# Moving the x tile of the first pair ahead of the cumulative sums in the opening of a two-block transformer kernel

## The chip, the cores and the metric

The kernel runs on one core of a Trainium2 chip. The metric is device time in microseconds (us) for one execution of the whole program. Engine names are those of the profile: PE is TensorE (PEld its weight loads), DVE is VectorE, ACT is ScalarE, POOL is GpSimd, SP is SyncE, and ACTq and SPq are the DMA issues of ScalarE and SyncE.

## The reference

One sequence of 512 tokens with 1024 features goes through two blocks. The first block has attention next to a state-space mixer (SSD), and then an MLP; the second has a gated recurrence and latent attention. Only the start of the SSD mixer matters here:

```
h = rms_norm(x, norm1_w) * (1 + scale1) + shift1
q, k, v, xBC, z, dt_raw, gates = split(h @ w_in)
xBC = silu(depthwise_conv_centred(xBC, conv_w, conv_b))      # 5 taps along the tokens
dt  = softplus(dt_raw + dt_bias);  a = dt * (-exp(A_log))
A_cs = cumsum(a, within chunks of 128 tokens)
y = ssd_chunked(xs * dt, a, B, C)    # exp of differences of A_cs, products with B, C and xs
y = rms_norm((y + D * xs) * silu(z), ssd_norm_w)
```

## The kernel before

Everything is held with features on the 128 partitions and 512 tokens along the free axis. A matmul against weights is a "tile": 128 output features, eight blocks of 128 input features. Each block is three matmuls of 128x512, high times high, high times low and low times high part (`split_mm`, L1153 to L1155), so a full tile is 24 matmuls. The weights come as a stream of slabs of four blocks, in the order in which TensorE uses the tiles: SyncE loads a slab (`w_raw`, L504), ScalarE rounds it (`w_hi`, L639, called from `hi_upto`), GpSimd makes the remainder (`w_lo`, L595), and TensorE waits for the latter. `tile_in(name)` on ScalarE first brings the rounding six slabs ahead of the tile and then waits for the tile itself. The tile x of pair 0 reads slabs 6 and 7, z of pair 0 slabs 8 and 9. The call `first_tap(("xs", 0))` rounds slabs 11 and 12 on its way, `z_act(0)` slabs 13 and 14.

The mixer's 32 heads go in 16 pairs, in a loop over `i`. The order of work on each engine is written out by hand. Ahead of the loop stands the opening: TensorE makes the tiles dt, B, C, then the cumulative sums (`by_chunk` L1348, rows in `YP` L1352, totals in `STF` L1353), then x and z of pair 0. The sums wait for `a_ready`, the end of a long softplus on VectorE (`log1p`, up to L1939).

A convolution has three steps. Its first tap is made by ScalarE for B, C and x of pair 0 (`first_tap`, L727) and by VectorE for all later tiles (L1897); VectorE adds four more taps (`conv_taps`, L1904); ScalarE takes the tanh (`conv_act`, L700), VectorE the last product of the SiLU (`conv_silu`, L1917). B and x share the buffer `t[0]`, so that the first tap of x waits for `conv_silu` of B.

ScalarE, once `cs_done` says that the sums are there, copies their rows (L735), writes them to a scratch in DRAM (L738), takes the exponential of the totals (`decB`, L736, which needs another function table), and then the tanh of B and of C. The decay `wdec` (L742) and `load_cs(0)` (L746), the DMA that reads the rows back for every partition (`cs_rows`), come next.

VectorE, after its taps for B and C, does `conv_silu(B)`, then `csT` (L1946), `dtw` (L1949, sets `tot_e`), `lnCs` (L1952), `conv_silu(C)`, `conv_taps(x)`, `wS` (L1956), `conv_silu(x)`, `z_gate(0)` (L1923).

The loop of pair 0 begins on TensorE with the transposes of x (L1376), which wait for `conv_silu(x)`; then B's transposes, the product of B and C, the x tile of pair 1, the states, two more tiles, and the product with M (L1417), which waits for VectorE's `M` (L2021).

Of the kernel before, what the change touches and what calls it, by code (L numbers as in the profile page):

```python
# [277 lines left out]
def build(nc, d):  # L278

    with ExitStack() as ctx:  # L280
# [185 lines left out]
        def wait_evac(eng, name):  # L466
            b, used = BANK_OF[name]
            eng.wait_ge(evac[b], used + 1)

        def gb(name):  # L470
            return bank[BANK_OF[name][0]]
# [155 lines left out]
        def _(act):  # L627
# [14 lines left out]
            def tile_in(name):  # L642
                hi_upto(slab_of(name) + AHEAD)
                wait_tile(act, name)
# [49 lines left out]
            def conv_act(name):  # L694
                q = CONV_AT[name]
                tile_in(name)
                wait_evac(act, name)
                if q >= 2:
                    act.wait_ge(conv_done, q - 1)
                A(t[2 + q % 2][:, :], t[q % 2][:, :], ACT.Tanh).then_inc(conv_th, 1)  # L700
# [21 lines left out]
            def first_tap(name):  # L722
                q, i = CONV_AT[name], CONV_CH[name]
                tile_in(name)
                if q >= 2:
                    act.wait_ge(conv_done, q - 1)
                A(t[q % 2][:, :], gb(name)[:, :], ACT.Identity, scale=cwh[:, 2 * 24 + i:2 * 24 + i + 1],  # L727
                  bias=cwh[:, 5 * 24 + i:5 * 24 + i + 1]).then_inc(tap_done, 1)
# [9 lines left out]
            act.dma_start(d["cs"], csF).then_inc(cs_dram, 16)  # L738
            conv_act(("B", 0))
            conv_act(("C", 0))  # L740
            act.wait_ge(tot_e, 1)
            A(wS[:, :, :], dtw[:, :, :], ACT.Exp).then_inc(wdec, 1)  # L742

            def load_cs(i):
                src = d["cs"].rearrange("(d h) n -> d h n", d=2)[:, 2 * i:2 * i + 2, :]
                act.dma_start(csB[:, :, :].rearrange("p (d h) n -> p d h n", d=2),  # L746
                              src.partition_broadcast(P)).then_inc(csb_in, 16)

            act.wait_ge(cs_dram, 16)
            load_cs(0)  # L750
            first_tap(("xs", 0))
            conv_act(("xs", 0))
            z_act(0)

# [245 lines left out]
            for (kind, n), (kind1, _) in zip(RNN_STEPS, RNN_STEPS[1:] + [("end", 0)]):  # L1000
                if kind == "xb":
                    conv_first(n)
                    if n >= RNN_HALF + RNN_LAG:
                        gate_hi(n - RNN_HALF - RNN_LAG)
                    if n < RNN_LAG:
                        conv_hi(n)
                elif kind == "gates":
                    gates(n)
                    if n + RNN_LAG < RT:
                        conv_hi(n + RNN_LAG)  # L1010
                    if n in ROOTS_AT:
                        roots(*ROOTS_AT[n])
                else:
                    gate_tanh(n)
                    if n >= RNN_HALF:
                        hi_upto(slab_of(RNN_AHEAD[n - RNN_HALF]) + AHEAD)
                    if kind1 != "xb":
                        gate_hi(n)
# [113 lines left out]
        def _(pe):  # L1132
            mm = nc.tensor.matmul

            def start(name):

                b, used = BANK_OF[name]
                if used:
                    pe.wait_ge(evac[b], used)
                elif b == 2:  # L1140
                    pe.wait_ge(ck_x, CKT + CQT)

            def weights(name):

                _, at, blocks = TILES[name]
                for n in range(at, at + blocks):
                    if n == at or n % BPS == 0:
                        pe.wait_ge(lo_done, n // BPS + 1)
                    yield n // BPS % RING, (n % BPS) * P

            def split_mm(out, lh, ll, rh, rl, first, last):

                mm(out, lh, rh, start=first, stop=False)  # L1153
                mm(out, lh, rl, start=False, stop=False)  # L1154
                return mm(out, ll, rh, start=False, stop=last)  # L1155

            def feature_tile(name, hi, lo, ready=None, mid=None):

                start(name)
                blocks = TILES[name][2]  # L1160
                for k, (b, o) in enumerate(weights(name)):
                    if ready:
                        pe.wait_ge(*(ready(k) if callable(ready) else (ready[0], ready[1] + k + 1)))
                    ins = split_mm(gb(name)[:, :], whi[b][:, o:o + P], wlo[b][:, o:o + P], hi(k), lo(k), k == 0,
                                   k == blocks - 1)
                    if mid and k == blocks // 2 - 1:
                        mid()
                ins.then_inc(gemm_done, 1)
# [171 lines left out]
            ins.then_inc(dt_turned, 1)  # L1340
            feature_tile(("B", 0), in_a, in_a_lo)
            feature_tile(("C", 0), in_a, in_a_lo)

            pe.wait_ge(a_ready, 1)
            by_chunk = STB[:, 0:NCH * R2].rearrange("p (c r) -> p c r", c=NCH)
# [6 lines left out]
                    mm(YP[r, c * P:(c + 1) * P], aT[:, c, r], tri, start=True, stop=True)  # L1352
            ins = mm(STF[:, 0:NCH * R2], ones, aT[:, :, :].rearrange("p c r -> p (c r)"), start=True, stop=True)  # L1353
            ins.then_inc(cs_done, 1)
            feature_tile(("xs", 0), in_a, in_a_lo)
            feature_tile(("z", 0), in_a, in_a_lo)

            pe.wait_ge(decb, 1)
# [385 lines left out]
        def _(ve):  # L1744
# [216 lines left out]
            def so_evac(name):  # L1961
                _, g, m = name
                wait_tile(ve, name)
                if g == 0:
                    inc_evac(V.tensor_copy(xF[:, m, :], gb(name)[:, :]), name)
                else:
                    inc_evac(V.tensor_tensor(xF[:, m, :], xF[:, m, :], gb(name)[:, :], ALU.add), name)
# [682 lines left out]
```

## Time and profile before

| What | Value |
|---|---|
| Median of 3 runs | 1624.05 us (1623.69 to 1625.41) |
| The profiled execution | 1623.27 us |
| Its span | 1621.5 us |
| PE busy | 1578.2 us, 97% of the span |
| DVE busy | 985.5 us, 61% |
| ACT busy | 761.4 us, 47% |
| POOL busy | 793.4 us, 49% |
| Mean granted clock of TensorE | 0.992 |

A span runs from the first to the last instruction; the execution's own time is 1.77 us longer. TensorE's matmuls are pipelined, so that a matmul is shown with 0.39 us but the next begins 0.227 us after it. Times in a timeline are counted from the start of the span. PEclk is the granted share of TensorE's full clock of 2.4 GHz; 0.50 is 1.2 GHz.

### The profile page before, as it was taken

How to read it: one execution, taken by the hardware profiler on the slowest of the kernel's cores; microseconds unless marked ns; L12 is line 12 of the kernel's file. 1: busy time of each engine (PE TensorE's matmuls, PEld its weight loads, DVE VectorE, ACT ScalarE, POOL GpSimd, SP SyncE). 2: the span in 40 equal slices, each digit the busy share in tenths (PEclk: the TensorE clock that was granted, in tenths of full speed). 3: DMA queues.
4: the chain of work that ended last, by engine and by line, in shares of the span. 5: the costliest groups of instructions: out<-in, count | busy, mean ns of one | idle time of the engine just before them, and what ended most of it. 6: DMA issues, size and time to landing. Idle time of an engine off the chain costs nothing. (4 is left out here: it accounts for less than half of the span.)

```text
span 1621.5 us, 23646 instructions
## 1 busy us (share of the span) xinstructions
PE 1578.2 (97%) x8181; PEld 1294.4 (80%) x8181; DVE 985.5 (61%) x1315; ACT 761.4 (47%) x1388; POOL 793.4 (49%) x578
## 2 busy tenths in 40 slices
PE   8899999999999999999999999999999999999997
PEld 5778888888788789887778888888888778777876
DVE  4798888888449797587351311212278875557562
ACT  4675676676533644323342333324467646433432
POOL 1555666566646410256744444544644557334433
PEclk9999999999999999999999999999999999999998
DMA  8434434433322200467423333333332333222202
GB/s 315 122 123 124 130 111 118 137 115 114 110 80 77 59 27 1 143 234 248 154 78 103 93 99 96 98 98 91 98 91 78 94 104 103 68 63 52 66 23 88
DMA packets 76389, 171.29 MB, mean 106 GB/s; under 512 B 8256, under 2 KB 8640, under 8 KB 72832
## 3 DMA queue, kind: packets, MB, share of 16 engines
q1 hardware_dynamic: 68976, 133.09, 28.5%
q10 hardware_dynamic: 7312, 36.83, 6.5%
q8 instruction: 66, 1.08, 0.3%
q14 instruction: 35, 0.29, 0.1%
HBM read 167.67 MB, written 2.23 MB: 105 GB/s over the span
## 5 line engine op out<-in xcount | busy, mean ns | idle before, releaser
L595 POOL TENSOR_TENSOR w_lo<-w_raw,w_hi 128x512 fp32r<-128x512 f32 x457 | 663.7, 1473 | 597.6 <-ACT w_hi L639 597.0
L1153 PE MATMUL bank<-a_hi,w_hi 128*128 128x512 f32 x1040 | 415.1, 399 | 7.1 <-DVE a_lo L1796 2.5
L1155 PE MATMUL bank<-a_hi,w_lo 128*128 128x512 f32 x1040 | 406.7, 391 | 0.0
L1154 PE MATMUL bank<-a_lo,w_hi 128*128 128x512 f32 x1040 | 406.2, 391 | 0.0
L639 ACT ACTIVATE w_hi<-w_raw 128x512 fp32r<-128x512 f32 x457 | 263.2, 620 | 146.3 <-PE bank L1155 128.7
L1153 PE MATMUL bank<-b_hi,w_hi 128*128 128x512 f32 x600 | 237.0, 395 | 2.0 <-DVE gate_silu L2296 2.0
L1153 PEld LDWEIGHTS bank<-a_hi,w_hi 128*128 128x128 f32 x1040 | 196.2, 189 | 52.4 <-issue 7.7
L1155 PE MATMUL bank<-b_hi,w_lo 128*128 128x512 f32 x600 | 234.5, 391 | 0.0
L1154 PE MATMUL bank<-b_lo,w_hi 128*128 128x512 f32 x600 | 234.3, 390 | 0.0
L1155 PEld LDWEIGHTS bank<-a_hi,w_lo 128*128 128x128 f32 x1040 | 196.1, 189 | 42.3
L1154 PEld LDWEIGHTS bank<-a_lo,w_hi 128*128 128x128 f32 x1040 | 196.4, 189 | 41.5 <-issue 1.9
L1153 PEld LDWEIGHTS bank<-b_hi,w_hi 128*128 128x128 f32 x600 | 113.1, 189 | 26.9 <-DVE gate_silu L2296 3.8
L1155 PEld LDWEIGHTS bank<-b_hi,w_lo 128*128 128x128 f32 x600 | 113.0, 188 | 24.4
L1154 PEld LDWEIGHTS bank<-b_lo,w_hi 128*128 128x128 f32 x600 | 113.0, 188 | 22.8
L2229 DVE SCALAR_TENSOR_TENSOR x_stream<-bank,small,x_stream 128x512 f32<-128x512 f32 x32 | 24.0, 751 | 140.4 <-PE bank L1155 140.4
L2222 DVE TENSOR_TENSOR tmp<-tmp 128x512 f32<-128x512 f32 x32 | 23.5, 735 | 119.3 <-ACT tmp L926 119.3
L777 ACT ACTIVATE M<-cs_rows,log_dt_minus_cs 128x128 f32<-128x128 f32 x256 | 76.5, 389 | 0.0
L536 POOL TENSOR_TENSOR square_sum<-square_sum,sq 128x512 f32<-128x512 f32 x31 | 45.3, 1460 | 62.9 <-ACT sq L651 62.9
L1904 DVE SCALAR_TENSOR_TENSOR tmp<-bank,small,tmp 128x510 f32<-128x510 f32 (+1 forms) x96 | 71.9, 750 | 4.8 <-ACT tmp L727 1.5
L926 ACT ACTIVATE tmp<-bank 128x512 f32<-128x512 f32 x32 | 19.1, 597 | 98.8 <-PE bank L1155 98.8
L1990 DVE TENSOR_TENSOR C_decayed<-C_decayed,C_feat 128x2048 f32<-128x2048 f32 x16 | 50.3, 3142 | 17.7 <-ACT C_decayed L768 17.7
L1480 PEld LDWEIGHTS bank<-v_and_ones,probs 128*128 128x128 f32 x512 | 60.3, 192 | 0.8
(352 smaller groups left out, 2419.5 us busy)
## 6 DMA issues: line engine op xcount, KB each, us to landing
w_raw<-ws SPq DMA_DIRECT2D x457, 256.0 KB, 2.7
cs_rows<-cs_scratch ACTq DMA_DIRECT2D x16, 1024.0 KB, 5.2
ada_piece<-ada ACTq DMA_DIRECT2D x16, 1024.0 KB, 5.0
ada_piece<-ada SPq DMA_DIRECT2D x8, 1024.0 KB, 17.8
x_stream<-x SPq DMA_DIRECT2D x2, 1024.0 KB, 8.1
x_stream<-x ACTq DMA_DIRECT2D x1, 2048.0 KB, 8.8
out<-x_stream SPq DMA_DIRECT2D x8, 256.0 KB, 2.1
rope_table<-rope ACTq DMA_DIRECT2D x1, 512.0 KB, 4.3
```

The lines of the kernel that those rows point to most:

```text
L536: nc.gpsimd.tensor_tensor(sq_sum[:, :], first[:, :], sq[n % 2][:, :], ALU.add).then_inc(sq_added, 1)
L595: nc.gpsimd.tensor_tensor(wlo[b][:, :], raw[n % RAW_RING][:, :], r32(whi[b][:, :]), ALU.subtract)\
L639: A(whi[n % RING][:, :], raw[n % RAW_RING][:, :], ACT.Copy).then_inc(hi_done, 1)
L777: ins = A(Dm[:, r, w], csB[:, r, w], ACT.Identity, bias=lnCs[:, c, h:h + 1])
L1153: mm(out, lh, rh, start=first, stop=False)
L1154: mm(out, lh, rl, start=False, stop=False)
L1155: return mm(out, ll, rh, start=False, stop=last)
L1480: ins = mm(OQ[h % 2][:, i * W:(i + 1) * W], PT[:, c, i * P:(i + 1) * P], vv[:, c, h // 4, :], start=(c == 0 and i == 0), stop=(c == NCH - ...
L1904: ins = V.scalar_tensor_tensor(out[:, o], src[:, s], cwh[:, j * 24 + i:j * 24 + i + 1], out[:, o], ALU.mult, ALU.add)
L1990: V.tensor_tensor(Ex[:, :, :], Ex[:, :, :], CF[g % 2][:, None, :].broadcast_to([P, 4, SEQ]), ALU.mult)\
L2222: v(V.tensor_tensor(full[:, :], r[:, :], r[:, :], ALU.mult))
L2229: inc_evac(V.scalar_tensor_tensor(xF[:, m, :], gb(name)[:, :], modc[:, 5 * KT + m:5 * KT + m + 1], xF[:, m, :], ALU.mult, ALU.add), name)
```

## The change

On TensorE the x tile of pair 0 goes from behind the cumulative sums to ahead of them, so that the order is dt, B, C, x, sums, z. On ScalarE the call `first_tap(("xs", 0))`, with the two slab roundings that it issues, goes from behind `load_cs(0)` to ahead of `wdec`, `cs_dram`'s wait and `load_cs(0)`. The order of VectorE, GpSimd and SyncE, and the order of the weights in the stream, stay as they are. No instruction is added or taken away.

```
@@ scalar @@
             act.dma_start(d["cs"], csF).then_inc(cs_dram, 16)
             conv_act(("B", 0))
             conv_act(("C", 0))
+            first_tap(("xs", 0))
             act.wait_ge(tot_e, 1)
             A(wS[:, :, :], dtw[:, :, :], ACT.Exp).then_inc(wdec, 1)
...
             act.wait_ge(cs_dram, 16)
             load_cs(0)
-            first_tap(("xs", 0))
             conv_act(("xs", 0))
             z_act(0)
@@ tensor @@
             feature_tile(("B", 0), in_a, in_a_lo)
             feature_tile(("C", 0), in_a, in_a_lo)
+            feature_tile(("xs", 0), in_a, in_a_lo)
 
             pe.wait_ge(a_ready, 1)
...
             ins.then_inc(cs_done, 1)
-            feature_tile(("xs", 0), in_a, in_a_lo)
             feature_tile(("z", 0), in_a, in_a_lo)
```

## Rows read from the trace of the kernel before

**Rows 1.** Timeline of PE around the sums: start us, us, engine, line, operation, count, [idle before].
```profile
53.29 0.39 PE L1155 MATMUL bank<-a_hi,w_lo 128*128 128x512 f32 x1
56.59 0.71 PE L1348 MATMUL bank<-a,consts 128*128 128x128 f32 x4 [2.92 <-DVE a L1939]
...
58.23 0.70 PE L1353 MATMUL bank<-a,consts 128*128 128x256 f32 x2
58.58 0.58 PE L1153 MATMUL bank<-a_hi,w_hi 128*128 128x512 f32 x1
```

**Rows 2.** Timeline of PE at the start and end of pair 0.
```profile
69.44 0.39 PE L1155 MATMUL bank<-a_hi,w_lo 128*128 128x512 f32 x1
71.13 0.63 PE L1376 MATMUL bank<-consts,x_feat 128*128 128x128 f32 x4 [1.31 <-DVE x_feat L1917]
...
90.76 0.44 PE L1417 MATMUL bank<-M,X_tok 128*64 128x128 f32 x4
```

**Rows 3.** Timeline of ACT and ACTq behind the sums.
```profile
58.97 0.59 ACT L735 ACTIVATE M<-bank 64x512 f32<-64x512 f32 x1 [2.31 <-PE bank L1353]
...
61.16 0.62 ACT L700 ACTIVATE tmp<-tmp 128x512 f32<-128x512 f32 x1
62.66 0.63 ACT L700 ACTIVATE tmp<-tmp 128x512 f32<-128x512 f32 x1 [0.88 <-DVE tmp L1904]
...
64.00 0.41 ACTq L746 DMA_DIRECT2D cs_rows<-cs_scratch  x1
64.51 1.15 ACT L639 ACTIVATE w_hi<-w_raw 128x512 fp32r<-128x512 f32 x2
65.57 0.76 ACT L727 ACTIVATE tmp<-bank,small 128x512 f32<-128x512 f32 x1
69.55 0.63 ACT L700 ACTIVATE tmp<-tmp 128x512 f32<-128x512 f32 x1 [3.22 <-issue]
...
72.73 1.91 ACT L768 ACTIVATE C_decayed<-cs_rows 128x2048 f32<-128x2048 f32 x1
```

**Rows 4.** Timeline of DVE behind the taps of B and C.
```profile
62.48 0.68 DVE L1917 SCALAR_TENSOR_TENSOR B_feat<-tmp 128x512 f32<-128x512 f32 x1
...
63.87 0.42 DVE L1952 TENSOR_TENSOR log_dt_minus_cs<-cs,dt_work 128x256 f32<-128x256 f32 x1
64.21 0.68 DVE L1917 SCALAR_TENSOR_TENSOR C_feat<-tmp 128x512 f32<-128x512 f32 x1
66.36 3.10 DVE L1904 SCALAR_TENSOR_TENSOR tmp<-bank,small,tmp 128x510 f32<-128x510 f32 x4 [1.48 <-ACT tmp L727]
...
70.29 0.69 DVE L1917 SCALAR_TENSOR_TENSOR x_feat<-tmp 128x512 f32<-128x512 f32 x1 [0.49 <-ACT tmp L700]
```

**Rows 5.** Timeline of POOL, the remainders of the weight slabs.
```profile
45.66 6.71 POOL L595 TENSOR_TENSOR w_lo<-w_raw,w_hi 128x512 fp32r<-128x512 f32 x5 [0.29 <-ACT w_hi L639]
65.22 2.54 POOL L595 TENSOR_TENSOR w_lo<-w_raw,w_hi 128x512 fp32r<-128x512 f32 x2 [12.84 <-ACT w_hi L639]
...
84.55 6.47 POOL L595 TENSOR_TENSOR w_lo<-w_raw,w_hi 128x512 fp32r<-128x512 f32 x4 [2.97 <-ACT w_hi L639]
```

**Rows 6.** Timeline of DVE later in pair 0.
```profile
86.96 1.22 DVE L2021 TENSOR_TENSOR M<-M,bank 128x1024 f32<-128x1024 f32 x1
88.10 1.78 DVE L1917 SCALAR_TENSOR_TENSOR x_feat<-tmp 128x512 f32<-128x512 f32 x1
```

**Rows 7.** DMA issues of 30 to 120 us: queue, count, KB each, median us to landing.
```profile
cs_rows<-cs_scratch ACTq DMA_DIRECT2D x3, 1024.0 KB, 5.3
```

**Rows 8.** Stretches of 1 us: busy us of PE, PEld, DVE, ACT, POOL, then PEclk, DMA share, GB/s.
```profile
14.00:15.00 1.00, 0.67 (x8) 0.46 (x12) 0.84 (x2) 0.67 (x3) 0.00 (x0) 0.53 1.01 426
...
17.00:18.00 1.00, 1.00 (x8) 0.63 (x5) 0.00 (x0) 0.00 (x0) 0.00 (x0) 0.76 0.97 410
...
55.00:56.00 1.00, 0.00 (x0) 0.00 (x0) 0.93 (x3) 0.80 (x1) 0.00 (x0) 1.00 0.00 0
```

**Rows 9.** Timeline of PE at the first fall of the clock.
```profile
14.33 1.94 PE L1263 MATMUL bank<-ada_piece,small 128*32 128x256 f32 x16 [2.46 <-DMA ada_piece<-ada]
```

More of the change, by code:

```diff
@@ L740, in _ @@
             conv_act(("C", 0))
+            first_tap(("xs", 0))
             act.wait_ge(tot_e, 1)
@@ L750, in _ @@
             load_cs(0)
-            first_tap(("xs", 0))
             conv_act(("xs", 0))
@@ L1342, in _ @@
             feature_tile(("C", 0), in_a, in_a_lo)
+            feature_tile(("xs", 0), in_a, in_a_lo)
             pe.wait_ge(a_ready, 1)
@@ L1354, in _ @@
             ins.then_inc(cs_done, 1)
-            feature_tile(("xs", 0), in_a, in_a_lo)
             feature_tile(("z", 0), in_a, in_a_lo)
```

## The prediction, made before the changed kernel ran

> **What bounds the kernel now.** I read the page first: TensorE is busy for 97% of the span, so that time can only be won or lost where TensorE stands idle or runs at a lower clock. The waits of PE in the stretch of the opening, and then its timeline, show two holes there. After the C tile TensorE is idle for 2.92 us until VectorE has finished the softplus [rows 1]. After the z tile it is idle for 1.31 us until VectorE's SiLU of x is done [rows 2]. Then I read the timelines of ScalarE, VectorE and GpSimd between these two holes [rows 3 to 5], because they say what the second hole hangs on, and last the 1 us stretches with the granted clock [rows 8].
>
> What the reader is to see in them is which chain ends last before the transposes of x at 71.13. Backwards: the SiLU of x on VectorE at 70.29, the tanh at 69.55, the taps of x at 66.36, ScalarE's first tap at 65.57, the two slab roundings at 64.51 [rows 3, 4]. From the SiLU of B at 62.48 on, VectorE had 1.48 us to spare before the taps of x [rows 4].
>
> **The change on TensorE.** The x tile can begin where the C tile ends: the C tile's last matmul starts at 53.29, so x starts at 53.52. Its weights are ready: slabs 6 to 10 are the five remainders that end at 52.37 [rows 5]. Its 24 matmuls at 0.227 us take 5.44 us, to 58.96. By then VectorE's `a` has long been there (TensorE used it at 56.59), so the sums go without a wait. They took 1.99 us until the next tile's start and 2.34 us until their last result (58.93) [rows 1]. So the z tile starts at 60.95, where before it started at 58.58 + 5.44 = 64.02; its last matmul starts at 66.37 in place of 69.44 [rows 2]. Up to here TensorE is 3.1 us ahead: the hole of 2.92 us is filled. Its bank holds B's result, which VectorE's taps, unmoved, have read by 59.5, 1.4 us before z starts.
>
> But the sums themselves come later: `cs_done` at 58.96 + 2.34 = 61.30 against 58.93, that is 2.37 us. Everything that is queued behind it on ScalarE moves with it.
>
> **The change on ScalarE.** The copy of the sums' rows moves from 58.97 to 61.34 and the tanh of B from 61.16 to 63.53, ending at 64.15 [rows 3]. The tanh of C waited for VectorE's taps before (62.66); now it follows at once, some 0.5 us behind the tanh of B, at 64.05. Next is now the moved tap, with its two slab roundings ahead of it: they start at 64.58, practically where they did (64.51), so that the first tap runs at 65.64 against 65.57 [rows 3]. That is the gain that the second edit leaves: it makes up the time that the first edit costs ScalarE, no more.
>
> Behind the tap stand `wdec` and the issue of `load_cs(0)`, which goes from 64.00 to about 66.3. The load lands 5.3 us later [rows 7], at 71.6; its reader ran at 72.73 [rows 3], and is later in the new order. So the load costs nothing, with 1.1 us of cover at the least. If the cover were gone (a landing 1.1 us later than the median), ScalarE's exponential would be late, and behind it M; M was ready at 88.18 [rows 6] and TensorE took it at 90.76 [rows 2], another 2.6 us. The write of the rows is issued 2.4 us later as well, and is read over 4 us after it, as before. SyncE's and GpSimd's queues keep their order, and the roundings that they wait for keep their time.
>
> **What VectorE makes of it.** VectorE's own order isn't changed. The SiLU of B must wait for its tanh: 64.15 plus the 0.11 us that lie between tanh and SiLU of x [rows 3, 4] is 64.26, against 62.48. From there the old distances give `lnCs` at 65.65 and the SiLU of C at 65.99, ending at 66.67 [rows 4]. The taps of x would then start 0.3 us later than before, now behind VectorE's own queue and no longer behind ScalarE.
>
> This takes the durations of a free VectorE. GpSimd's two remainders began 0.71 us after the roundings, at 65.22, and last 2.54 us [rows 3, 5]; in the new order they fill 65.29 to 67.83. Before, the SiLU of C was over at 64.89, ahead of them. Now `lnCs` and the SiLU of C fall right into them. The same SiLU form takes 0.68 us with GpSimd quiet [rows 4] and 1.78 us at 88.10 [rows 6], inside a run of four such remainders [rows 5]: 1.10 us more. If GpSimd's two instructions hold the two of VectorE one after the other, the SiLU of C ends 0.68 us after 67.83, at 68.5. The taps start there: 2.1 us later than before. The bounds are 0.3 us (no collision), 1.4 us (one of the two pays 1.10) and 2.5 us (both pay it in full). I take 2.1, for the four remainders of 84.55 are the same kind of work with the same inputs. From the taps on the old distances hold (taps, tanh, SiLU, transposes: 4.77 us), so TensorE's transposes of x start at 73.2 in place of 71.13.
>
> The Trainium skill (GPSIMD Engine Reference, Specifications) says that GpSimd's SBUF interfaces are shared with VectorE and that instructions with two SBUF inputs contend. By it `csT`, `dtw` and the taps, which read PSUM, would go free and `lnCs` and the SiLU of C would pay; with its 2.1 us in place of the undisturbed 0.3 us the sum is 1.8 us higher. The row of the slow SiLU agrees.
>
> **The clock.** TensorE's second hole grows: from about 66.8 to 73.2 is 6.4 us, in place of 1.31. The granted clock is 1.00 at 55 us, in the middle of the 2.92 us hole, and after it; but at 14 us, after a hole of 2.46 us behind a run of small matmuls, it fell to 0.50, that is from 2.4 to 1.2 GHz, and stayed there to about 17.5 us [rows 8, 9]. So two holes of nearly one size went both ways, and the new one is over twice as long as either. I expect a fall, at nine in ten. Its price from the rows is 3.4 us at half speed, 1.7 us of work. The bounds are nothing (it stays up), and 2.5 us if the low stretch behind the restart is half as long again. It counts in full: from 71.13 to 90.76 TensorE had no wait in pair 0, and VectorE's taps of the next x wait for TensorE.
>
> The Trainium skill (TensorE: Matmul & The Clock Gate, What's actually happening) calls the throttled clock the default, which only activity lifts. By it the fall is certain in a hole of 6.4 us and the sum is 2.1 + 1.7 = 3.8 us; by the 2.92 us hole alone it would be 2.1 us. The row at 14 us is on the page's side.
>
> **The sum.** VectorE's chain +2.1 us, clock +1.7 us, the load and the weights 0. The 2.92 us that are won at the softplus are inside the first term: they were spent in the second hole. Later work doesn't take the delay up, as each pair's exponentials wait for the pair before (the product with M of pair 0, at 90.76, is what all of pair 1 follows from). On the profiled execution 1623.27 + 3.8 = 1627.1; the median of the runs is 0.78 us above it, so 1624.05 + 3.8 = 1627.8.
>
> **The rivals.**
> 1. Collision, but no fall of the clock: +2.1, 1626.2. For it speaks the 2.92 us hole at full clock; against it the length of the new one. Chance 0.10.
> 2. Fall of the clock, but no collision (GpSimd starts late, or VectorE slips through): +0.3 + 1.7 = +2.0, 1626.1. It needs VectorE some 0.7 us earlier against GpSimd. The hole is 4.6 us. Chance 0.12.
> 3. Neither: +0.3, 1624.4; the change does nothing but move the hole. Chance 0.04.
> 4. The other side: the sums' rows are later by less than I make it, and VectorE's 1.48 us of idle time before the taps of x close. The point where it turns is a delay of `cs_done` of 2.06 us (then the SiLU of C ends at 66.36); with a delay under 0.6 us all of the 1.48 us are won: 1622.6. Against it: the x tile's 5.44 us less the 2.92 + 0.17 us of the hole are plain arithmetic. Chance 0.04.
>
> **The numbers.** My forecast, collision and fall, has 0.68, and 0.02 are left for what I don't see. A measurement of this kernel can tell about 0.2%, 3.25 us, from no change. The forecast's own range is 1626.3 to 1629.2 (collision 1.4 to 2.5, clock 0.8 to 2.5), and 3.25 us lie inside it: about three quarters of its chance lie above. With the rest that gives slower 0.54, the same 0.44 (the remainder of the forecast and all four rivals), faster 0.02, since even the fourth rival stays within 0.2%. The range 1625.4 to 1629.2 leaves out the third and the fourth rival and the tails.
>
> **What would show it.** In the profile after: TensorE goes from the C tile to x without a hole; `cs_done`'s copy on ScalarE at about 61.3; the first tap of x at 65.6; `lnCs` and the SiLU of C longer than 0.42 and 0.68 us, beside two remainders on GpSimd; taps of x at 68.5; the transposes at 73.2; PEclk at 0.5 for some 3 us from there; everything later shifted by a constant. The prediction is wrong if VectorE's two instructions keep their short durations, if PEclk stays at 1.00, or if a later wait of TensorE shrinks and takes the delay up.

## The result, and the profile after

The changed kernel is slower: median 1626.81 us (31 runs, 1624.58 to 1630.34) against 1623.69 us of the kernel before (31 runs, 1621.07 to 1627.91). The ratio is 1.0021, with a 95% interval of 1.0016 to 1.0027, that is 3.4 us (2.6 to 4.4); the two medians by themselves are 3.1 us apart. The prediction had 1627.8 us, 3.8 us more than the 1624.05 us that it started from.

The profiled execution took 1627.35 us, its span 1625.5 us, 4.0 us more than the profiled one before. First the page: TensorE's busy time, 1578.8 us, is 0.6 us more than before; it is the idle time and the clock that changed.

```profile
span 1625.5 us, 23646 instructions
...
PE 1578.8 (97%) x8181; PEld 1296.7 (80%) x8181; DVE 986.6 (61%) x1315; ACT 760.7 (47%) x1388; POOL 793.7 (49%) x578
```

The waits of PE from 40 to 112 us (who waited for whom: us in total, times, longest):

```profile
PE bank L1376 <- DVE x_feat L1917: 6.4, 1, 6.4
PE bank L1417 <- DVE M L2021: 1.8, 1, 1.8
PE bank L1339 <- ACT M L714: 0.7, 1, 0.7
```

The wait of the sums for the softplus is gone, and the wait of the transposes is 6.4 us where it was 1.3 [rows 2]. TensorE's timeline around them:

```profile
59.55 0.61 PE L1349 MATMUL bank<-a,consts 128*128 128x128 f32 x4
60.08 1.07 PE L1353 MATMUL bank<-consts,a 128*32 128x128 f32 x16
61.08 0.70 PE L1354 MATMUL bank<-a,consts 128*128 128x256 f32 x2
61.43 0.58 PE L1153 MATMUL bank<-a_hi,w_hi 128*128 128x512 f32 x1
...
66.88 0.39 PE L1155 MATMUL bank<-a_hi,w_lo 128*128 128x512 f32 x1
73.66 1.09 PE L1376 MATMUL bank<-consts,x_feat 128*128 128x128 f32 x4 [6.39 <-DVE x_feat L1917]
74.54 1.06 PE L1385 MATMUL bank<-consts,B_feat 128*128 128x128 f32 x4
75.39 1.70 PE L1389 MATMUL bank<-C_feat,B_feat 128*128 128x128 f32 x8
76.84 0.47 PE L1153 MATMUL bank<-a_hi,w_hi 128*128 128x512 f32 x1
```

ScalarE behind the sums, to be held against [rows 3]:

```profile
61.81 0.59 ACT L735 ACTIVATE M<-bank 64x512 f32<-64x512 f32 x1 [4.56 <-PE bank L1354]
...
64.00 1.14 ACT L700 ACTIVATE tmp<-tmp 128x512 f32<-128x512 f32 x2
65.04 1.14 ACT L639 ACTIVATE w_hi<-w_raw 128x512 fp32r<-128x512 f32 x2
66.08 0.77 ACT L727 ACTIVATE tmp<-bank,small 128x512 f32<-128x512 f32 x1
66.18 0.41 ACTq L747 DMA_DIRECT2D cs_rows<-cs_scratch  x1
```

VectorE and then GpSimd in the same stretch, to be held against [rows 4, 5]:

```profile
56.71 0.42 DVE L1939 SCALAR_TENSOR_TENSOR a<-dt,dt_bias_and_A_log 128x256 f32<-128x256 f32 x1
...
64.66 0.69 DVE L1917 SCALAR_TENSOR_TENSOR B_feat<-tmp 128x512 f32<-128x512 f32 x1 [1.50 <-ACT tmp L700]
...
66.06 1.26 DVE L1952 TENSOR_TENSOR log_dt_minus_cs<-cs,dt_work 128x256 f32<-128x256 f32 x1
67.24 1.75 DVE L1917 SCALAR_TENSOR_TENSOR C_feat<-tmp 128x512 f32<-128x512 f32 x1
68.91 3.09 DVE L1904 SCALAR_TENSOR_TENSOR tmp<-bank,small,tmp 128x510 f32<-128x510 f32 x4
```

```profile
65.74 2.69 POOL L595 TENSOR_TENSOR w_lo<-w_raw,w_hi 128x512 fp32r<-128x512 f32 x2 [12.77 <-ACT w_hi L639]
```

`lnCs` takes 1.26 us and the SiLU of C 1.75 us, beside GpSimd's two remainders, where they took 0.42 and 0.68 us ahead of them. Last the granted clock, in stretches of 1 us (the third number from the end is PEclk):

```profile
69.00:70.00 1.00, 0.00 (x0) 0.00 (x0) 0.96 (x2) 0.00 (x0) 0.00 (x0) 0.95 0.65 197
70.00:71.00 1.00, 0.00 (x0) 0.00 (x0) 0.96 (x2) 0.00 (x0) 0.00 (x0) 0.50 0.93 354
...
75.00:76.00 1.00, 1.00 (x6) 1.00 (x5) 1.00 (x2) 0.36 (x1) 0.87 (x1) 0.50 0.30 25
76.00:77.00 1.00, 1.00 (x8) 1.00 (x7) 0.15 (x1) 1.00 (x2) 0.00 (x0) 0.64 0.75 231
```

It fell to 0.50 (1.2 GHz) at the end of the stretch from 69 us, in the middle of the hole, and was back at full only in the stretch from 76 us: some 6.8 us at half clock, of which 3.8 us lie in the hole and 3.1 us behind the restart at 73.66. The transposes, B's transposes and the product of B and C took 3.18 us from first start to the start of the tile behind them, against 1.71 us.

**Distances from one point.** Executions differ by some us in the opening ahead of all this: the softplus's last instruction starts at 56.12 us in the profile of before and at 56.71 us in that of after, though nothing ahead of it was changed. So in all that follows I count from the start of VectorE's last softplus instruction (`a`, L1939 before). "Clock price" is the distance from the transposes to the product with M, less the 19.63 us that it has before; a fall ahead of the transposes, as in e2 and e6, is not in it.

| Kernel | sums' rows on ACT | lnCs, us | SiLU of C, us | taps of x | transposes | product with M | clock price |
|---|---|---|---|---|---|---|---|
| before | 2.85 | 0.42 | 0.68 | 10.24 | 15.01 | 34.64 | 0 |
| after | 5.10 | 1.26 | 1.75 | 12.20 | 16.95 | 38.03 | 1.45 |
| e1 tile only | 5.08 | 0.41 | 0.69 | 11.81 | 16.58 | 38.11 | 1.90 |
| e2 tap only | 3.48 | 0.41 | 1.78 | 10.71 | 15.48 | 35.07 | 0 |
| e3 hole filled | 5.10 | 1.26 | 1.75 | 12.20 | 16.95 | 36.55 | 0 |
| e4 late roundings | 5.10 | 0.41 | 0.69 | 10.28 | 15.04 | 36.29 | 1.62 |
| e5 e3 and e4 | 5.10 | 0.41 | 0.68 | 10.27 | 15.60 | 35.20 | 0 |
| e6 before, early tap | 3.59 | 0.42 | 0.69 | 10.74 | 15.50 | 35.10 | 0 |
| e7 split tile | 2.85 | 0.41 | 0.69 | 8.69 | 13.45 | 33.07 | 0 |
| e8 e6, clock kept | 2.85 | 0.41 | 0.69 | 9.16 | 13.92 | 33.52 | 0 |
| e9 e7, clock kept | 2.85 | 0.41 | 0.68 | 8.69 | 13.45 | 33.07 | 0 |
| e10 SiLU of C later | 2.85 | 0.42 | 1.08 | 8.09 | 14.45 | 34.08 | 0 |

Behind pair 0 the shift stays constant. The last pair's transposes are at 411.08 us before and 415.06 after, the first of the eight last instructions of VectorE at 1613.47 and 1617.53: 3.98 and 4.06 us later, of which 0.59 us come from ahead of the softplus and 3.39 us from the stretch of the change.

**What the distances leave out.** Ahead of `a` and behind the product with M the kernels do the same work, yet the profiles differ there. The next table has how long the granted clock was at 0.50 in the opening (added up from stretches of 1 us, 2 to 50 us), where `a` starts, how long the clock was at 0.50 between 430 and 450 us, and the time from the product with M to the end of the span.

| Profile | half clock in the opening, us | start of `a` | half clock at 430 to 450, us | product with M to the end |
|---|---|---|---|---|
| before | 3.4 | 56.12 | 3.4 | 1530.7 |
| after | 3.4 | 56.71 | 3.4 | 1530.8 |
| e1 | 0 | 54.95 | 3.4 | 1531.7 |
| e2 | 0 | 55.52 | 0 | 1529.4 |
| e3 | 0 | 55.45 | 3.4 | 1530.6 |
| e4 | 0 | 54.88 | 0 | 1529.0 |
| e5 | 6.8 | 57.88 | 0 | 1529.2 |
| e6 | 6.8 | 57.93 | 0 | 1529.3 |
| e7 | 0 | 55.91 | 3.4 | 1530.8 |
| e8 | 0 | 55.33 | 3.4 | 1530.9 |
| e9 | 10.2 | 59.76 | 0 | 1529.0 |
| e10 | 0 | 56.05 | 3.4 | 1530.9 |

The rest of the execution takes 1530.6 to 1530.9 us with the fall at 430 to 450 us and 1529.0 to 1529.4 us without it, whatever the edit (e1 has its other falls elsewhere: none near 748 us, where the other eleven have 3.4 us, and 10.2 in place of 6.8 us at 810 to 830 us). So nothing that is won or lost in the stretch of the change is given back behind it, and the clock also falls, in some executions and not in others, in places that no edit touched. Much of the spread of the runs goes with it. Of the runs of before beside the experiments, those with a mean granted clock of 0.991 have a median of 1624.6 us (12 runs), with 0.992 1623.4 us (42), with 0.993 1621.9 us (41). A thousandth of the clock's mean is 3.2 us at half clock, or some 1.6 us of work.

### The profile page after: what moved, and what is told of

Read it like the earlier page. It is cut to its first block and busy times, and to the rows that moved or that the text cites. A ratio compares the mean times of both kernels' runs of the same rounds, so it can differ in the third digit from the quotient of the medians.

```text
span 1625.5 us, 23646 instructions
## 1 busy us (share of the span) xinstructions
PE 1578.8 (97%) x8181; PEld 1296.7 (80%) x8181; DVE 986.6 (61%) x1315; ACT 760.7 (47%) x1388; POOL 793.7 (49%) x578
## 3 DMA queue, kind: packets, MB, share of 16 engines
q8 instruction: 66, 1.08, 0.3%
```

## The experiments

The theory is that three things add up: the sums, and ScalarE's chain behind them, come later and use up VectorE's spare time; VectorE's two instructions meet GpSimd's remainders; and TensorE restarts at half clock. The rivals are that one of the last two costs nothing (TensorE or VectorE waits anyway), and that the hole at the softplus is worth something by itself.

| Kernel | median, us (runs) | before beside it, us (runs) | ratio | 95% interval |
|---|---|---|---|---|
| e1 | 1625.67 (11) | 1623.55 (33) | 1.0011 | 1.0002 to 1.0020 |
| e2 | 1623.27 (11) | 1623.55 (33) | 0.9999 | 0.9990 to 1.0008 |
| e3 | 1624.34 (11) | 1623.55 (33) | 1.0005 | 0.9996 to 1.0014 |
| e4 | 1623.84 (11) | 1623.55 (33) | 1.0003 | 0.9994 to 1.0012 |
| e5 | 1623.20 (11) | 1622.81 (27) | 1.0001 | 0.9992 to 1.0010 |
| e6 | 1623.44 (11) | 1622.81 (27) | 0.9999 | 0.9990 to 1.0008 |
| e7 | 1622.38 (11) | 1622.81 (27) | 0.9996 | 0.9987 to 1.0005 |
| e8 | 1621.86 (12) | 1623.07 (23) | 0.9994 | 0.9984 to 1.0004 |
| e9 | 1621.77 (11) | 1623.07 (23) | 0.9993 | 0.9984 to 1.0002 |
| e10 | 1623.62 (11) | 1623.07 (15) | 1.0003 | 0.9994 to 1.0012 |

The intervals are some 1.5 us to each side, as large as the effects, so that the terms are read from the distances above, one profile for each kernel, and the medians say whether they are contradicted. They show two things by themselves: the whole intervals of e3, e4 and e5 lie below that of the changed kernel (1.0016 to 1.0027), so that each of these edits makes it faster; and none of e2 to e10 is told from before.

### e1: only the tile is moved

```
             feature_tile(("C", 0), in_a, in_a_lo)
+            feature_tile(("xs", 0), in_a, in_a_lo)
...
             ins.then_inc(cs_done, 1)
-            feature_tile(("xs", 0), in_a, in_a_lo)
```

> Only TensorE's edit: x tile ahead of the sums; ScalarE's first tap stays behind load_cs. The theory (the sums come 2.4 us later, and VectorE pays 1.9 us for lnCs and the SiLU of C beside GpSimd's two remainders) expects that the roundings are issued behind load_cs, at about 66.7 on the changed kernel's time axis, so that the remainders begin after the SiLU of C: lnCs back to 0.42 us, the SiLU of C back to 0.68 us, but the tap on ScalarE later (about 67.8 to 68.5). Taps of x at about 68.6 in place of 68.9: 0.3 us better than the changed kernel, +3.1 us against before, the clock still falling. A rival (the second edit is what saves time) expects it over 1 us slower than the changed kernel.

VectorE's three instructions and GpSimd's remainders in its timeline:

```profile
64.28 0.41 DVE L1952 TENSOR_TENSOR log_dt_minus_cs<-cs,dt_work 128x256 f32<-128x256 f32 x1
64.61 0.69 DVE L1917 SCALAR_TENSOR_TENSOR C_feat<-tmp 128x512 f32<-128x512 f32 x1
66.76 3.10 DVE L1904 SCALAR_TENSOR_TENSOR tmp<-bank,small,tmp 128x510 f32<-128x510 f32 x4 [1.47 <-ACT tmp L727]
```

```profile
65.62 2.49 POOL L595 TENSOR_TENSOR w_lo<-w_raw,w_hi 128x512 fp32r<-128x512 f32 x2 [14.42 <-ACT w_hi L639]
```

With the roundings behind the load, the remainders start after the SiLU of C, and both short durations are back. The transposes are 0.37 us earlier than in the changed kernel, as expected, though ScalarE's tap is 1.65 us later. Here ScalarE's tap is what VectorE's taps wait for (1.47 us), and they start 1.57 us later than before. So the second edit brought nothing in all: the earlier tap by itself is worth 1.53 us at the taps of x (11.81 here, 10.28 in e4 below), but it took the roundings along, and with them the collision, which took 1.92 us back. The clock fell here too and cost 1.90 in place of 1.45 us, so that the product with M is no earlier than in the changed kernel. The median is 2.1 us above before, less than the expected 3.1; its interval (0.3 to 3.2 us) holds both, and just misses the 3.47 us of the profile's distances.

### e2: only the tap is moved

```
             conv_act(("C", 0))
+            first_tap(("xs", 0))
             act.wait_ge(tot_e, 1)
...
             load_cs(0)
-            first_tap(("xs", 0))
```

> Only ScalarE's edit: the sums are not delayed, the first tap of x and its two roundings go ahead of wdec. The theory expects the tap about 1.2 us earlier than before, but the remainders of GpSimd then begin at about 64 and catch lnCs or the SiLU of C (one or both at 1.2 and 1.8 us), so that the taps of x start within 0.5 us of before: time within 0.5 us of before, clock at full speed. The rival (no collision) expects -1.4 us against before.

The time is the expected one, within 0.3 us of before, and the SiLU of C takes 1.78 us beside the remainders, which start 7.77 us behind `a`. But the clock is not at full speed. The sums and the first products of the x tile in TensorE's timeline, and the stretch in between:

```profile
55.99 0.71 PE L1348 MATMUL bank<-a,consts 128*128 128x128 f32 x4 [2.92 <-DVE a L1939]
56.63 1.18 PE L1352 MATMUL bank<-consts,a 128*32 128x128 f32 x16
...
59.19 0.63 PE L1154 MATMUL bank<-a_lo,w_hi 128*128 128x512 f32 x1
59.62 0.63 PE L1155 MATMUL bank<-a_hi,w_lo 128*128 128x512 f32 x1
```

```profile
57.00:58.00 1.00, 1.00 (x15) 0.69 (x10) 0.96 (x2) 0.00 (x0) 0.00 (x0) 0.72 0.00 0
58.00:59.00 1.00, 1.00 (x3) 0.82 (x4) 0.96 (x3) 0.00 (x0) 0.00 (x0) 0.50 0.00 0
```

Behind the same hole of 2.92 us as in the profile of before, where the clock stayed up [rows 1, 8], it fell here, some 1.5 us after TensorE had started on the sums again: a matmul of 128x512 starts every 0.43 us in place of 0.227. ScalarE's tap then waited 1.69 us for the x tile, and VectorE's taps started when it was done. So this run does not show the collision alone.

### e3: the hole filled with idle matmuls

Nothing reads the results of the 32 matmuls; the transposes overwrite them in their bank.

```
             feature_tile(("z", 0), in_a, in_a_lo)
+            for _ in range(32):
+                mm(XT[:, 0:3 * P], identb, cstb[:, :], start=True, stop=True)
```

> The changed kernel with 32 idle matmuls (bf16, 128x384, into a free bank) behind the z tile, about 5.4 us that fill most of the 6.4 us hole. The theory expects no fall of the clock: the transposes start where they did in the changed kernel, the first tile of pair 0's loop 1.5 us earlier relative to them, total 1.5 us below the changed kernel, +1.9 us against before. The rival (the 1.5 us at low clock are covered by VectorE's work anyway) expects no difference from the changed kernel.

TensorE's timeline:

```profile
65.85 5.37 PE L1358 MATMUL bank<-consts_bf 128*128 128x384 bf16 x32
...
72.40 0.63 PE L1378 MATMUL bank<-consts,x_feat 128*128 128x128 f32 x4 [1.18 <-DVE x_feat L1919]
72.86 0.60 PE L1387 MATMUL bank<-consts,B_feat 128*128 128x128 f32 x4
73.30 1.06 PE L1391 MATMUL bank<-C_feat,B_feat 128*128 128x128 f32 x8
```

The transposes start exactly where they did in the changed kernel, 16.95 us behind `a`, but take 0.63 in place of 1.09 us, and the product with M comes 1.48 us earlier. That is the clock's price in this profile, all of it on the path; the rival is out. Against before 1.91 us are left (median +0.8 us, interval -0.6 to +2.3).

### e4: the tap early, its roundings late

```
             def first_tap(name):
                 q, i = CONV_AT[name], CONV_CH[name]
-                tile_in(name)
+                if name[0] == "xs":
+                    wait_tile(act, name)
+                else:
+                    tile_in(name)
...
             load_cs(0)
+            hi_upto(slab_of(("xs", 0)) + AHEAD)
```

> The changed kernel with the first tap ahead of wdec but without its two slab roundings, which go behind load_cs. The theory expects GpSimd's remainders to begin at about 67.2 in place of 65.7, lnCs 0.42 and SiLU of C 0.68 us, the taps of x at 67.0 in place of 68.9: 1.8 us below the changed kernel if the clock still falls in a hole of some 4.6 us, so about +1.8 us against before; if the clock stays up there, +0.3 us. The rival (lnCs and SiLU are slow for another reason, such as PSUM reads) expects the same durations as in the changed kernel and the same time.

VectorE's and GpSimd's timelines:

```profile
64.22 0.41 DVE L1956 TENSOR_TENSOR log_dt_minus_cs<-cs,dt_work 128x256 f32<-128x256 f32 x1
64.56 0.69 DVE L1921 SCALAR_TENSOR_TENSOR C_feat<-tmp 128x512 f32<-128x512 f32 x1
65.16 3.10 DVE L1908 SCALAR_TENSOR_TENSOR tmp<-bank,small,tmp 128x510 f32<-128x510 f32 x4
```

```profile
65.57 2.49 POOL L595 TENSOR_TENSOR w_lo<-w_raw,w_hi 128x512 fp32r<-128x512 f32 x2 [14.43 <-ACT w_hi L639]
```

The remainders begin behind the two instructions. ScalarE's tap is 0.64 us earlier too (8.73 us behind `a` in place of 9.37), but in neither kernel do the taps of x wait for it: they follow the SiLU of C. They start 10.28 us behind `a` in place of 12.20: 1.92 us less, of which the two instructions' excess is 0.84 + 1.07 = 1.91. The four taps, which read PSUM, run beside the remainders at their old 3.10 us. So the collision costs 1.91 us. The delay of the sums reaches the taps of x with 0.04 us as long as ScalarE's tap is early; with the tap behind the load it was 1.57 us (e1). The hole is 4.49 us here; the clock fell 0.4 us behind its end and cost 1.62 us. The median is 0.3 us above before, less than the 1.65 us of the profile, and inside its interval.

### e5: both mends

The edits of e3 and e4 together.

> The changed kernel with both mends: 32 idle matmuls behind the z tile and the two slab roundings behind load_cs. The theory (delay of the sums 2.4 us of which 0.3 us reaches TensorE, collision 1.7 to 1.9 us, clock 1.5 us) expects nothing but the 0.3 us to be left: within 0.5 us of before, transposes of x about 0.3 us later than before. The idle matmuls last 5.4 us and the hole only 4.6 us, so they may themselves hold the transposes up to 0.8 us.

The product with M is 0.56 us later than before, and that is the idle matmuls' own end: the transposes follow them without a wait. Nothing else is left of the slowdown, and the median is 0.4 us above that of before.

### e6: the kernel before with the early tap

The edits of e4 on the kernel before, TensorE's order untouched.

> The kernel before with the first tap of x ahead of wdec and its roundings behind load_cs; TensorE's order as before. The theory expects VectorE's 1.48 us of idle time before the taps of x to close: taps of x at 64.9 to 65.1 in place of 66.36, transposes and everything later 1.3 us earlier, the hole in front of them gone: -1.3 us against before. The rival (the roundings, now later, hold TensorE's or GpSimd's later work) expects no gain.

A miss in the profile: the transposes are 0.49 us later than before. ScalarE's tap shows why:

```profile
67.85 0.78 ACT L730 ACTIVATE tmp<-bank,small 128x512 f32<-128x512 f32 x1 [2.76 <-PE bank L1159]
```

```profile
59.00:60.00 1.00, 1.00 (x18) 0.84 (x16) 0.93 (x3) 0.00 (x0) 0.00 (x0) 0.87 0.00 0
60.00:61.00 1.00, 1.00 (x7) 0.65 (x3) 0.96 (x2) 0.00 (x0) 0.00 (x0) 0.50 0.00 0
61.00:62.00 1.00, 1.00 (x4) 0.81 (x3) 1.00 (x2) 0.48 (x1) 0.00 (x0) 0.50 0.00 0
```

The sums start at 58.40 behind the hole of 2.92 us, and the clock fell again, some 1.3 us after that. The x tile ended late, and the tap, now in front, waited for it.

### e7: the x tile split around the sums

On e6, four of the x tile's eight blocks ahead of the sums and four behind them (`xs_products(n)` makes the next n blocks; its definition is left out here):

```
+            xs_products(4)
 
             pe.wait_ge(a_ready, 1)
...
             ins.then_inc(cs_done, 1)
-            feature_tile(("xs", 0), in_a, in_a_lo)
+            xs_products(KT - 4).then_inc(gemm_done, 1)
```

> Half of the x tile (4 of 8 blocks, 2.72 us) ahead of the sums, half behind them, and the first tap early with late roundings. The sums wait for the softplus as before and are not delayed. The theory (VectorE's own chain is the bound between the sums and the transposes) expects no more than the kernel with the early tap alone: the 2.9 us hole at the softplus is filled but comes back in front of the transposes, -1.3 us against before, unless the clock falls in the new hole of about 2.9 us, then 0. The rival (TensorE's hole at the softplus is worth something by itself) expects -3 us or more.

The hole at the softplus is 0.20 us, the sums are not delayed (2.85 us), the taps of x start right behind the SiLU of C, and the hole in front of the transposes is 2.45 us, in which the clock stayed up. The product with M is 1.57 us earlier than before, not 3: the taps of x now follow VectorE's own queue without a wait. The median is 0.4 us below before.

### e8: e6 with the clock kept up

On e6, 14 idle matmuls in the hole at the softplus.

> The kernel before with the early tap and the late roundings, and 14 idle matmuls (2.3 us) in the hole behind the C tile. In the profile of the early tap alone the clock fell in that hole (0.50 from 60 to 62 us), the x tile came late and ScalarE's tap waited 2.8 us for it. The theory (that fall ate the gain) expects full clock throughout, the tap 8.1 us behind the end of the softplus in place of 9.9, the transposes at 13.7 us in place of 15.5 (15.0 before), the product with M at 33.3 us in place of 34.6 before: -1.3 us against before. The rival (x tile and tap are not what the taps on VectorE wait for) expects the transposes at 15 us again.

The clock stays at 1.00, the tap runs 8.34 us behind `a` in place of 9.92, the transposes at 13.92 in place of 15.50, and the product with M is 1.12 us earlier than before. So the fall of the clock was what took e6's gain: 1.58 us at the product with M. What the filled hole at the softplus is worth by itself is the difference to e7: 0.45 us, since here ScalarE's tap still waits 1.17 us for the x tile and in e7 it does not.

### e9: e7 with the clock kept up

On e7, 12 idle matmuls in the hole in front of the transposes.

> The split x tile with the early tap and late roundings, and 12 idle matmuls (2.0 us) in the hole in front of the transposes (2.45 us in its profile, where the clock stayed up). The theory expects the same distances from the softplus as without them (transposes 13.45, product with M 33.07 us, 1.6 us less than before), with the falls of the clock that some executions may have there excluded: a median 1 to 2 us below before. The rival (what is won in the opening is lost later) expects the same time as before.

The same distances as e7 to 0.01 us, with the hole at 0.48 us. It has the lowest ratio of all, 0.9993, and its interval still reaches to 1.0002: faster by 1.57 us in the profile's distances, and not shown faster by the runs. The rival, that the gain is lost later, is out by the profiles: from the product with M to the end it takes 1529.0 us, no more than the others that have no fall at 430 to 450 us.

### e10: the SiLU of C behind the taps of x

On e7, with 8 idle matmuls, and on VectorE:

```
-            conv_silu(("C", 0))
             conv_taps(("xs", 0))
+            conv_silu(("C", 0))
```

> The split x tile, early tap, late roundings, 8 idle matmuls (1.3 us) in front of the transposes, and on VectorE the SiLU of C behind the four taps of x in place of ahead of them. The theory (VectorE's queue between the sums and the taps of x is what sets the transposes) expects the taps of x at 8.2 us behind the end of the softplus in place of 8.7, the transposes at 12.9 to 13.1 in place of 13.45 (15.0 before), the product with M at 32.6 us, 2 us below before. The rival (GpSimd's remainders now catch the SiLU of C behind the taps, or the tanh of x is what is waited for) expects 13.4 us and more again.

A miss, and the rival's reason. VectorE's and GpSimd's timelines:

```profile
64.14 3.10 DVE L1921 SCALAR_TENSOR_TENSOR tmp<-bank,small,tmp 128x510 f32<-128x510 f32 x4
67.15 1.08 DVE L1934 SCALAR_TENSOR_TENSOR C_feat<-tmp 128x512 f32<-128x512 f32 x1
68.16 0.41 DVE L1973 TENSOR_TENSOR dt_decay<-dt_decay,dt 128x256 f32<-128x256 f32 x1
68.61 1.75 DVE L1934 SCALAR_TENSOR_TENSOR x_feat<-tmp 128x512 f32<-128x512 f32 x1
```

```profile
65.15 2.54 POOL L595 TENSOR_TENSOR w_lo<-w_raw,w_hi 128x512 fp32r<-128x512 f32 x2 [12.84 <-ACT w_hi L639]
68.55 2.94 POOL L595 TENSOR_TENSOR w_lo<-w_raw,w_hi 128x512 fp32r<-128x512 f32 x2 [0.86 <-ACT w_hi L639]
```

The taps are at 8.09 us as expected, but the SiLU of C now meets the end of the first remainders (1.08 us) and the SiLU of x the next ones (1.75 us): the transposes are at 14.45 us, 1.0 us later than in e9. The product with M is still 0.56 us earlier than before, in place of the 2 us expected.

## Why the prediction was right

**TensorE's own gain.** The hole at the softplus was filled, and in this order none of it arrived, as forecast. The sums' rows on ScalarE came 2.25 us later (forecast 2.37; the sums took 1.88 us to the next tile where 1.99 were assumed).

**ScalarE's moved tap.** Forecast "practically where it was", 65.64 against 65.57: it runs 9.37 us behind `a`, before 9.45. e1 shows that its edit could have been left out. The load behind it is issued at 66.18, even ahead of `wdec`, and nothing waits for it.

**The delay without the collision.** Forecast 0.3 us, measured 0.04 us (e4, with the tap early; e1 shows 1.57 us where it is late, so that this term is small only because of the second edit). Two things make up most of the difference: I had counted to the end of the SiLU of C, though the next instruction starts some 0.08 us before that end, and the sums were 0.12 us less late.

**The collision.** Forecast 1.8 us on top, measured 1.91 us (e4 against the changed kernel), from both instructions, and the taps 1.96 us later in all, against 2.1. The picture behind the number was right too: the SiLU of C ends at 68.99, 0.56 us behind the end of the second remainder at 68.43, as if it had run only then (forecast 0.68 us behind it). The Trainium skill (GPSIMD Engine Reference, Specifications) names the contention for VectorE instructions with two SBUF inputs or in a two-port mode. The runs agree: the taps, with a PSUM input, kept 3.10 us beside the remainders.

**The clock.** It fell, as forecast; 1.7 us were forecast and the changed kernel's profile paid 1.45 us (1.48 by e3, 1.62 in e4, 1.90 in e1). The forecast let 3.4 us at half clock begin with the restart. In fact the low stretch was 6.8 us long, and it is luck that its start in the hole left 3.1 us for the work behind; e1 had 4.0 us of work at half clock and paid 1.90, e4 3.4 us and paid 1.62. The shorter holes went both ways: see the last section.

**The sum.** 1.94 us at the transposes and 1.45 us of clock are 3.39 us in the profile; 3.4 us by the ratio, 3.8 us forecast. The later work took up nothing (1530.7 and 1530.8 us from the product with M to the end). The ratio 1.0021 lies right at the bound of 0.2%, and its interval on both sides of it, so that the runs don't settle which of the forecast's two likely outcomes, slower or the same, came true. Two of its sums are a little off: 3.8 us with 2.2 and 5.0 us as bounds end at 1629.05, not 1629.2, and its chances add up to some 0.51 for slower and 0.47 for the same, not 0.54 and 0.44. Neither changes the forecast.

**The rivals.** The first (no fall) is e3's time (+1.91 us by its distances, +2.1 forecast), the second (no collision) e4's (+1.65, +2.0 forecast); neither is what the changed kernel does. The condition of the fourth, sums that are not delayed, was built as e7, with late roundings besides: there the 1.5 us that it named are won, in the profile.

What stays open: e7 to e9 are 1.1 to 1.6 us faster by their distances, but no interval excludes 1. What decides whether the clock falls behind a hole of 2.4 to 4.1 us in a given execution was not found. The start of `a` is latest where the opening spent most time at half clock (57.9 us and later with 6.8 us and more, 56.1 us and earlier with none), but no run changed the opening to show that this is the cause.

## What to carry to other kernels

Work that is moved ahead of a wait makes everything behind that wait later: before filling an idle stretch, follow what hangs on the instructions that are pushed back, and fill it with no more than it holds (four blocks of the tile, not eight). A helper that is moved takes its side work with it, here two slab roundings, and with them the moment at which another engine starts; check what that engine then meets. And a hole that is moved into another may cost more than the two did: all three holes of some 4.5 us and more behind the z tile put TensorE at half its clock, at the restart or 0.4 us behind it.

## What the runs showed of the hardware that was not expected

- The length of a hole did not decide whether the granted clock fell. It fell in two of three profiles with the same hole of 2.92 us at the softplus (e2 and e6, not before), and there only when TensorE had been at work again for 1.5 and 1.3 us; it stayed up in the 2.45 us of e7, and fell with 4.49, 6.04 and 6.39 us. In front of L1263 in the opening, where the hole depends on a DMA, it fell with 2.46 us [rows 8, 9], 2.91 (e9), 3.67 (e6), 3.85 (e5) and 4.10 us (after), and stayed up with 3.04 (e8), 3.25 (e10), 3.29 (e4) and 3.58 us (e2). A hole of 2.4 us near 746 us went with a fall in eleven of the twelve profiles, and between 436 and 442 us the clock fell in seven of the twelve though no hole in the 8 us ahead was longer than 0.5 us; what TensorE did there was two groups of eight matmuls of one column (L1199). In the low stretch a 128x512 matmul starts every 0.43 us in place of 0.227. The kernel before has the same hole at the softplus and may carry such a fall in some executions; its one profile does not show it. Between e6 and e8 the fall there costs 1.58 us at the product with M. The Trainium skill (TensorE: Matmul & The Clock Gate, What's actually happening) says that activity releases the throttle; these holes show that a short pause can bring the low level back and need not.
- At the start of an execution PEclk shows 1.00 though TensorE is slow: in the profile of before, 24 idle matmuls of 128x384 from 5.09 us took 6.79 us, the first 17 of them some 0.32 us apart and the last ones 0.16 us, while e3's 32 of the same form took 5.37 us. So the column can't be trusted in the first 10 us. The last matmuls before the hole at 11.88 us did run at full speed, so that the fall at 14 us [rows 8] is a fall all the same.
- A VectorE instruction with two SBUF inputs that is issued while GpSimd's 1.3 us remainders run takes some 0.2 to 1.1 us longer: 0.42 to 1.26 us for 128x256, 0.68 to 1.08 or 1.75 us for 128x512. In the profile of before the last product of the SiLU (L1917) is issued 18 times in a run of remainders and takes 0.90 to 1.78 us, and 6 times with GpSimd quiet, at 0.68 or 0.69 us. A chain of short instructions pays it at each, so that the order against GpSimd counts for more here than the instructions' own time.
